# Early stages for the sample and the first 512 tokens only; attention, output and queries of the other 512 tokens among the experts' slots; one dense pair in place of two

## The chip, the cores and the metric

One core of one Trainium2 chip. The metric is device time in microseconds (us), the median of three runs. An engine's queue runs in program order and waits on semaphores: PE is TensorE (PEld its weight loads), DVE VectorE, ACT ScalarE, POOL GpSimd, SP the queue that starts most plain transfers.

## What is computed

One layer in float32 (1024 wide) over a prompt of 1024 tokens and a sample of 64 tokens with 256 cached keys and values:

```python
h   = rms(x, g_pre1) * (1 + sc1) + sh1          # sc, sh, gt: six vectors from silu(c) @ w_ada + b_ada
q, k, v, p = split(h @ w_in)                    # 4 x 512
o_a = stick_breaking(q, k_all, v_all)           # 8 heads of 64, strictly causal
o_b = multiscale_pool(p)                        # windows 2, 4, 8, 16
x   = x + gt1 * rms(concat(rms(o_a), rms(o_b)) @ w_out)
h2  = rms(x) * (1 + sc2) + sh2
x   = x + gt2 * rms(peer(h2))
```

Stick-breaking: z = q.k / 8, log_1mb = logsigmoid(-z), after = the reverse running sum of log_1mb over the keys, weight exp(logsigmoid(z) + after). PEER: h2 @ w_query gives each token eight heads of two 128-wide halves. Each half is scored against 128 keys; the best 16 of each half, then the best 16 of their 256 sums, name 16 of 16384 experts. An expert's output is softmax gate x gelu(h2 . its row of u_tab) x its row of v_tab: 128 rows of each table a token, 4 KB a row.

## The kernel before, in words

Five stages, each a block of its own, one after the other: `modulation` (L127), `projection` (L311), `attention` (L534), `output` (L1062), `experts` (L1363).

**Attention** runs four pairs of heads. A pair is 27 units: 8 for the first 512 queries (key blocks 3 to 0, two heads), 16 for the second 512 (key blocks 7 to 0), 3 for the sample. A unit is a score product on PE, logs on ACT, softplus work on DVE, the running sum on PE, an exponent on ACT, a mask or product on DVE and the value product on PE, with AHEAD = 2 units in flight and double-buffered loads of keys and values from SP. Beside it POOL scales w_out and the gains (last step L669).

**Output** takes nine tiles, the sample first, then eight of 128 tokens: squares and norms, the products with w_out (a half of 512 columns at a time into two pairs of PSUM banks, L1350), roots on ACT, scaling and newton steps on DVE, a residual add on POOL (L1295) and a second add. From the third tile on, the sample's query products (L934, 16 for each head and half) and scores (L944) are put in by a table: `heads = {2: [0], 3: [1], ..., 8: [6, 7]}`. `Find` (L882) holds the search of one head of one tile for the top 16 (16 steps on DVE and an exponent on ACT, L966); the sample's eight searches run in this stage.

**Experts.** `UNITS` are (tile n, head h), n = 0 the sample and 1 to 8 the prompt's tiles. A unit has 16 slots (8 for the sample, folded over 128 partitions), 1088 in all: slots 0 to 63 the sample, then 128 a tile. A slot is one column of experts: POOL gathers 128 rows of u_tab, one for each partition (512 KB, `gather_u`, L1569, L1573), into one of RU = 5 buffers, and DVE multiplies it with h2 and sums (L1888). After a unit's last slot ACT takes gelu (L1659) and DVE the weight. Into each slot DVE also puts one step of a search of a later unit (`target`: six units on, LAG = 2).

The v rows are `ITEMS`, 832 of them, added to PSUM by PE (`add_item`, L1979). Five tiles (0, 1, 4, 7, 8) are gathered: an item is one token's 128 rows (512 KB, `gather_v`, L1577, L1584) and four matmul instructions of 32 columns (L2010). Two pairs of tiles, PAIRS = ((2, 3), (5, 6)), are dense: 32 groups of one-hot products a tile (ACT L1720, DVE L1871, PE `make_group` L2023, ACT L1738) build a 16384 x 256 matrix G, and 128 blocks a pair then multiply it with v_tab as it lies (512 KB from SP, eight matmul instructions of 128 columns, L1990). Items use RV = 6 buffers. The order within the slots is written out by hand: `DUE` (L1404) gives how many items are done by which slot,

```python
DUE = [(0, 0), (72, 0), (192, 64), (200, 64), (504, 192), (528, 192), (716, 320), (732, 320), (890, 448), (908, 448),
       (1006, 512), (NU, 606)]
```

`BURST` (L1419) the slots of the one-hot groups, `NORM`, `FINISH`, `STORE` (L1433) a tile's end, `T_SLOT` (L1448) its transposes. All gathers go through POOL in one in-order queue: a slot's u gather, then its items. u gather s waits for DVE's dot s - 5, item v for PE's item v - 6. In the first units PE also makes the queries (L1934) and scores (L1947) of all prompt tiles, in two rounds of four tiles; SP stores the scores and ACT loads them for the search.

Of the kernel before, what the change touches and what calls it, by code (L numbers as in the profile page):

```python
# [5 lines left out]
ALU = mybir.AluOpType  # L6
# [64 lines left out]

def build(nc, A):
    with ExitStack() as outer:
# [6 lines left out]
        def sbuf(stack, name, shape, dt=F32):  # L80
            return stack.enter_context(nc.sbuf_tensor(name, shape, dt))
# [10 lines left out]
            "const": sbuf(outer, "const", [P, C_END]),  # L92
            "gains": sbuf(outer, "gains", [P, G_END]),
        }
        late = outer.enter_context(ExitStack())

        with ExitStack() as right:
            with ExitStack() as early:
                S["w_in"] = sbuf(early, "w_in_sb", [P, KC, 4 * DA])
                S["hT"] = sbuf(early, "hT", [P, KC, TOK])  # L100
                S["acol"] = sbuf(early, "acol", [P, 2, KC])
                S["bcol"] = sbuf(early, "bcol", [P, 2, KC])
                S["w_in_full"] = sem("w_in_full")
                modulation(nc, A, S)
                S["oT"] = right.enter_context(nc.sbuf_tensor("oT", [P, KC, TOK], F32, side="right"))
                projection(nc, A, S)

            S["find"] = Find(nc, S, late)
            S["w_out"] = right.enter_context(nc.sbuf_tensor("w_out_sb", [P, KC, D], F32, side="right"))
            for name in ("g1", "a2", "b2"):  # L110

                S[name] = [right.enter_context(nc.sbuf_tensor(f"{name}_{i}", [P, D], F32, side="right"))
                           for i in range(2)]
            S["w_out_full"], S["prepared"] = sem("w_out_full"), sem("prepared")
            with ExitStack() as gains_only:
                for name in ("gpost", "gpre"):
                    S[name] = gains_only.enter_context(nc.sbuf_tensor(name, [P, D], F32, side="right"))
                attention(nc, A, S)
            S["G0"] = sbuf(late, "G0", [P, NKEY * P])
            S["w_q"] = S["G0"][:, :].rearrange("p (k n) -> p k n", k=KC)  # L120
            S["keys"] = sbuf(late, "keys_sb", [P, 2 * PH, NKEY])
            S["w_q_full"] = sem("w_q_full")
            output(nc, A, S)
# [3 lines left out]
def modulation(nc, A, S):  # L127
# [10 lines left out]
    with ExitStack() as st:  # L138
        sb = lambda n, s, d=F32: st.enter_context(nc.sbuf_tensor(n, s, d))
        ada = [sb(f"ada{i}", [P, KC, CH]) for i in range(ADA)]  # L140
        c_sb = sb("c_sb", [P, KC * 2])
        ec = sb("ec", [P, KC * 2])
        silu = sb("silu", [P, KC * 2])
        mod = sb("mod", [2, NMOD * D])
        x = [sb(f"x{i}", [P, D]) for i in range(2)]
        xn = [sb(f"xn{i}", [P, D]) for i in range(2)]
        scol = sb("scol", [P, 2, KC])
        msq = sb("msq1", [P, NTILE])
        rs = sb("rs1", [P, NTILE])
        tmp = sb("tmp1", [P, NTILE])  # L150
# [44 lines left out]
        def _(act):  # L195
# [3 lines left out]
            act.dma_start(S["gains"][:, :], A["gains"][:, :]).then_inc(gains_in, 16)  # L199
# [111 lines left out]
def projection(nc, A, S):  # L311

    sem = S["sem"]
    const, gains, w_in, oT = S["const"], S["gains"], S["w_in"], S["oT"]
# [7 lines left out]
    with ExitStack() as st:  # L322
        sb = lambda n, s, d=F32: st.enter_context(nc.sbuf_tensor(n, s, d))
        ps = lambda n: st.enter_context(nc.psum_tensor(n, [P, 512], F32))
        stage = [sb(f"stage{i}", [P, 512]) for i in range(NB)]
        krow = [sb(f"krow{i}", [P, 4, P]) for i in range(2)]
        pT = sb("pT", [P, FA, PAD + SEQ])
        pTs = sb("pTs", [P, FA, PAD + DEC])
        sums = [sb(f"sums{i}", [P, PAD + SEQ]) for i in range(2)]
        w_pool = sb("w_pool_sb", [P, FA, P])  # L330
        prow = [sb(f"prow{i}", [HIST, DPOOL]) for i in range(2)]
# [53 lines left out]
        def _(act):  # L385
# [28 lines left out]
            for m, (g, r) in enumerate((g, r) for g in range(FA) for r in range(len(RANGES))):  # L414
                c0, n = RANGES[r]
                act.wait_ge(mix_done, m + 1)
                nc.scalar.activation(oT[:, FA + g, c0:c0 + n], ps_k[m % 2][:, 0:n], ACT.Copy,
                                     scale=gains[:, G_POOL + g:G_POOL + g + 1]).then_inc(mix_read, 1)
# [115 lines left out]
def attention(nc, A, S):  # L534
# [5 lines left out]


    sem = S["sem"]
    const, oT = S["const"], S["oT"]
    ntri, nones = const[:, C_NTRI:C_NTRI + P], const[:, C_NONES:C_NONES + P]
    mask = const[:, C_MASK:C_MASK + P]
    NZ, NS, NR, AHEAD = 4, 4, 3, 2
    LEAD = 4


    units = []  # L550
    for qc in range(2):
        top = 4 * qc + 3
        for kb in range(top, -1, -1):
            c0 = max(0, kb * P - qc * 512)
            for h in range(2):
                units.append(dict(h=h, bank=qc, kb=kb, c0=c0, c1=512, first=kb == top, diag=kb >= 4 * qc,
                                  last=kb == 0, opens=kb == top and h == 0, closes=kb == 0 and h == 1))
    for kb in (2, 1, 0):
        units.append(dict(h=2, bank=2, kb=kb, c0=0, c1=P, first=kb == 2, diag=kb == 2, last=kb == 0,
                          opens=kb == 2, closes=kb == 0))  # L560
    NU = len(units)
    seen = {0: 0, 1: 0, 2: 0}
    for u in units:
        if u["first"]:
            seen[u["h"]] = 0
        u["par"] = seen[u["h"]] % NR
        seen[u["h"]] += 1
    ND = sum(u["diag"] for u in units)
    for m, u in enumerate(units):
        u["nd"] = sum(v["diag"] for v in units[:m])  # L570
    PAIRS = FA
    with ExitStack() as st:
        sb = lambda n, s, d=F32: st.enter_context(nc.sbuf_tensor(n, s, d))
        ps = lambda n: st.enter_context(nc.psum_tensor(n, [P, 512], F32))
        kT = [sb(f"kT{i}", [P, SEQ]) for i in range(2)]
        kTs = [sb(f"kTs{i}", [P, 3 * P]) for i in range(2)]
        qz = [sb(f"qz{i}", [P, 2, SEQ]) for i in range(2)]
        qzs = [sb(f"qzs{i}", [P, P]) for i in range(2)]
        vz = [sb(f"vz{i}", [P, 2, NT, P]) for i in range(2)]
        vzs = [sb(f"vzs{i}", [P, 2, 3, P]) for i in range(2)]  # L580
        lt = [sb(f"lt{i}", [P, 512]) for i in range(NS)]
        spt = [sb(f"spt{i}", [P, 512]) for i in range(NS)]
        wt = [sb(f"wt{i}", [P, 512]) for i in range(NS)]
        R = [[sb(f"R{h}{i}", [P, 512]) for i in range(NR)] for h in range(3)]
        ps_z = [ps(f"ps_s{i}") for i in range(NZ)]
        ps_o = [ps(f"ps_o{i}") for i in range(3)]
        cleared = [sem(f"att_cleared{i}") for i in range(2)]
        kq_full = [sem(f"att_kq_full{i}") for i in range(2)]
        v_full = [sem(f"att_v_full{i}") for i in range(2)]
        z_done, l_done, sp_done, r_done, t_done, e_done, w_done, pv_done, o_read = (  # L590
# [1519 lines left out]
```

## Time and profile before

| what | value |
| --- | --- |
| median of 3 runs | 3728.04 us (3727.7 to 3728.31) |
| profiled execution, its own time | 3729.03 us |
| its span | 3727.2 us |
| granted TensorE clock, mean | 0.923 |
| busy share PE, DVE, POOL, ACT | 83%, 63%, 45%, 24% |
| modulation | 0 to 113 us |
| projection | 113 to 381 us |
| attention | 381 to 667 us |
| output | 667 to 898 us |
| slots, first to last dot | 909 to 3331 us |
| first and last dense block of the second pair | 2893 and 3621 us |
| end | 3727 us |

Busy shares are averages over stages with different limits. "PE busy" counts matmuls in flight, so a busy PE need not be at its peak; a DMA share of 1.0 means that the core's 16 DMA engines have packets all the time.

### The profile page before, as it was taken

The page shows a single profiled execution, that of the slowest core. Times are in us where ns is not written, and L with a number is a line of the kernel's source. Part 1 is how long each engine was busy: PE and PEld are TensorE (multiplying, and loading weights), DVE is VectorE, ACT ScalarE, POOL GpSimd, SP SyncE. Part 2 cuts the span into 40 slices and gives each one's busy share as a digit, 9 for nine tenths or more (in the row PEclk, how much of TensorE's full clock was granted, in tenths as well). Part 3 has the DMA queues.
Part 4 walks back from the last instruction along what each step waited for, and adds up shares of the span by engine and source line. Part 5 has one row for each costly group of instructions (what it writes and reads, how often), then busy time and mean ns, then how long its engine had stood idle before and what let it go on. Part 6 is the DMA issues. An engine that isn't in the chain of part 4 may idle for free.

```text
span 3727.2 us, 30960 instructions
## 1 busy us (share of the span) xinstructions
PE 3081.1 (83%) x8866; PEld 1274.8 (34%) x8866; DVE 2334.8 (63%) x6337; ACT 910.2 (24%) x2021; POOL 1660.8 (45%) x1710
## 2 busy tenths in 40 slices
PE   8999899992988865666666999966766999999998
PEld 2454455561433310022133444423223443223322
DVE  3102555296598789899998778779788875430001
ACT  1001667331221111135253000025245100000001
POOL 0000400023256667766664444447775446654445
PEclk9999999995999988787787999989997999999999
DMA  9300410314589999999998999989999999998888
GB/s 345 119 25 25 147 28 1 127 68 171 193 307 404 398 391 405 400 394 381 385 362 329 409 404 405 404 321 408 407 398 372 386 408 403 409 375 301 300 303 338
DMA packets 347355, 1132.66 MB, mean 304 GB/s; under 512 B 49478, under 2 KB 71238, under 8 KB 345002
## 3 DMA queue, kind: packets, MB, share of 16 engines
q0 software_dynamic: 239776, 872.55, 61.1%
q1 hardware_dynamic: 91280, 228.93, 16.5%
q10 hardware_dynamic: 16128, 29.22, 2.2%
q8 instruction: 68, 1.11, 0.1%
q14 instruction: 103, 0.84, 0.1%
HBM read 1099.77 MB, written 30.79 MB: 303 GB/s over the span
## 4 chain that ended last, share of the span: by engine, by line
PE 30%; DMA 20%; DVE 14%; POOL 6%; issue 5%; ACT 1%; SPq 0%; ACTq 0%; DVEq 0%; POOLq 0%
PE ps_y L1990 22%; DMA urow<-in_u_tab,idx 10%; DMA vrow<-in_v_tab,idxT 9%; DVE urow L1888 7%; POOL urow L1573 4%; PE ps_h L2010 3%; POOL vrow L1584 3%; DVE keys_sb L1871 2%; PE ps_g L2010 2%; PE ps_y L1934 1%; PE ps_y L2010 1%; DMA G<-h_d 1%; PE ps_g L2023 1%; DMA s_d<-G 1%; DVE scratch L1018 0%
## 5 line engine op out<-in xcount | busy, mean ns | idle before, releaser
L1888 DVE CUSTOM_DVE_ANT_0 urow<-urow,ps_h 128x1024 f32<-128x1024 f32 x1088 | 1323.1, 1217 | 425.1 <-DMA urow<-in_u_tab,idx 389.3
L1573 POOL DMA_INDIRECT urow<-in_u_tab,idx x1024 | 965.6, 943 | 747.7 <-DVE dots L1888 603.4
L1990 PE MATMUL ps_y<-vrow,G 128*128 128x512 f32 x2048 | 901.2, 598 | 4.3 <-issue 3.6
L1584 POOL DMA_INDIRECT vrow<-in_v_tab,idxT x576 | 542.2, 941 | 380.9 <-PE ps_y L1990 126.7
L2010 PE MATMUL ps_y<-vrow,keys_sb 128*32 128x512 f32 x1024 | 500.1, 717 | 192.9 <-DMA vrow<-in_v_tab,idxT 192.7
L1990 PEld LDWEIGHTS ps_y<-vrow,G 128*128 128x128 f32 x2048 | 385.6, 191 | 517.6 <-issue 516.7
L2023 PE MATMUL ps_g<-keys_sb 128*128 128x128 f32 x1024 | 180.8, 331 | 220.0 <-DVE keys_sb L1871 185.9
L2023 PEld LDWEIGHTS ps_g<-keys_sb 128*128 128x128 f32 x1024 | 153.3, 230 | 339.4 <-DVE keys_sb L1871 311.5
L2010 PEld LDWEIGHTS ps_y<-vrow,keys_sb 128*32 128x32 f32 x1024 | 90.9, 122 | 497.5 <-issue 283.3
L1852 DVE TENSOR_SCALAR msq<-msq 128x1 f32<-128x1 f32 (+1 forms) x9 | 1.3, 149 | 380.3 <-ACT rs L1753 380.3
L1934 PE MATMUL ps_y<-G 128*128 128x512 f32 x512 | 228.7, 603 | 0.7 <-ACT G L1787 0.7
L2010 PE MATMUL ps_g<-vrow,keys_sb 128*32 128x512 f32 x512 | 181.7, 598 | 21.9 <-DMA vrow<-in_v_tab,idxT 21.8
L508 PE MATMUL ps_z<-hT,w_in_sb 128*128 128x512 f32 (+1 forms) x576 | 190.4, 491 | 4.6 <-DVE hT L426 4.6
L1295 POOL TENSOR_TENSOR xo<-xo,ot 128x1024 f32<-128x1024 f32 (+1 forms) x9 | 21.1, 2341 | 350.2 <-DVE ot L1251 350.2
L1659 ACT ACTIVATE gelu<-dots 128x16 f32<-128x16 f32 (+1 forms) x72 | 15.5, 215 | 659.1 <-DVE dots L1888 656.5
L2010 PE MATMUL ps_h<-vrow,keys_sb 128*32 128x512 f32 x512 | 162.3, 605 | 8.3 <-DMA vrow<-in_v_tab,idxT 7.9
L1720 ACT ACTIVATE keys_sb<-iota,T 128x128 f32<-128x128 f32 x512 | 162.0, 390 | 0.4 <-issue 0.3
L1871 DVE TENSOR_SCALAR keys_sb<-iota,T 128x128 f32<-128x128 f32 x512 | 147.6, 365 | 3.3 <-PE ps_g L2023 3.3
L1738 ACT ACTIVATE G<-ps_g 128x512 f32<-128x512 f32 x128 | 76.3, 596 | 290.3 <-PE ps_g L2023 288.6
L603 POOL MEMSET kTs<- 128x384 f32 x1 | 0.4, 417 | 322.9 <-POOLq L322 322.9
L1934 PEld LDWEIGHTS ps_y<-G 128*128 128x128 f32 x512 | 97.2, 194 | 122.0 <-issue 120.9
L966 ACT ACTIVATE gexp<-gexp 128x16 f32<-128x16 f32 x72 | 15.5, 215 | 499.2 <-DVE gexp L1003 498.8
(235 smaller groups left out, 3374.1 us busy)
## 6 DMA issues: line engine op xcount, KB each, us to landing
vrow<-in_v_tab SPq DMA_DIRECT2D x256, 512.0 KB, 6.7
ada<-in_w_ada SPq DMA_DIRECT2D x12, 2048.0 KB, 12.6
urow<-in_u_tab,idx POOLq DMA_INDIRECT x1024, 8.3
vrow<-in_v_tab,idxT POOLq DMA_INDIRECT x576, 7.0
w_in_sb<-in_w_in SPq DMA_DIRECT2D x8, 1024.0 KB, 17.8
G<-in_w_query SPq DMA_DIRECT2D x8, 1024.0 KB, 14.9
s_d<-G SPq DMA_DIRECT2D x16, 512.0 KB
sc<-s_d ACTq DMA_DIRECT2D x64, 128.0 KB, 6.0
```

Source lines behind the costliest of these rows:

```text
L508: last = nc.tensor.matmul(z[:, 0:n], w_in[:, k, w0:w0 + P], hT[:, k, c0:c0 + n], start=(k == 0), stop=(k == KC - 1))
L1295: nc.gpsimd.tensor_tensor(x[0:rows, :], x[0:rows, :], ot[t % 2][0:rows, :], ALU.add).then_inc(x1_done, 1)
L1573: nc.gpsimd.indirect_dma_start(urow[s % RU][:, :], None, A["u_tab"][:, :], bass.IndirectOffsetOnAxis(ap=places[:, col:col + 1], axis=0)).t ...
L1584: nc.gpsimd.indirect_dma_start(vrow[v % RV][:, :], None, A["v_tab"][:, :], bass.IndirectOffsetOnAxis(ap=idxT[n % 2][:, t:t + 1], axis=0)). ...
L1720: own.add(nc.scalar.activation(oneB[u], iota[:, :], ACT.Abs, bias=T[:, 1, t:t + 1]))
L1738: nc.scalar.activation(G[x][:, :, GT * g:GT * (g + 1)], ps_g[:, 0:HALF].rearrange("p (t c) -> p c t", t=GT), ACT.Copy)\
L1871: nc.vector.tensor_scalar(oneA[u], iota[:, :], T[:, 0, t:t + 1], T[:, 2, t:t + 1], ALU.is_equal, ALU.mult).then_inc(a_ready, 1)
L1888: nc.vector.tensor_tensor_reduce(out=urow[s % RU][:, :], in0=urow[s % RU][:, :], in1=ps_h[:, :], scale=1.0, scalar=0.0, op0=ALU.mult, op1= ...
L1934: last = nc.tensor.matmul(ps_y[1][:, HALF * side:HALF * (side + 1)], w_q[:, k, c * P:(c + 1) * P], h2T[:, k, HALF * r:HALF * (r + 1)], sta ...
L1990: last = nc.tensor.matmul(ps_y[x][:, f], G[x][:, b, :], vrow[v % RV][:, f], start=(b == 0), stop=(b == NKEY - 1))
L2010: last = nc.tensor.matmul(sums(n)[r, f], W[:, b, 31 - a:63 - a], vrow[v % RV][:, f], start=(a == 0), stop=(a == 31), skip_group_check=True)
L2023: last = nc.tensor.matmul(ps_g[:, P * u:P * (u + 1)], oneB[u], oneA[u], start=True, stop=True, skip_group_check=True)
```

## The change

All SBUF room becomes one tensor, cut by hand (`Memory`, `Places`), so that buffers of the early stages and the slots can share places. `Attention` and `Output` become classes, whose parts the early blocks and the slots both call.

- **Attention** in its own stage keeps the units of the first 512 queries and the sample (BACK = 44 of 108). The other 64, two at a time, are put in at slots 68, 76, ... 316, a part at each slot of the eight.
- **Output** in its own stage keeps five tiles. The sample's query heads stand three to a tile in tiles 2 to 4, and two of the eight searches (heads 0 and 1) run there; the others go into the slots. Tiles 5 to 8 are put in at slots 328 to 387, a step at a slot. POOL's two adds of a tile go into its stream of gathers.
- **Queries** of tiles 1 to 4 stay at the first units; those of 5 to 8 move to the units of tile 4 (slots 448 to 575). w_out and w_query are loaded a second time, and ACT scales w_out.
- **Items.** One dense pair, (5, 6): 128 blocks. Tiles 0 to 4, 7 and 8 are gathered: 832 gathered items, 960 in all. 40 blocks run by themselves, 88 in turn with one token of tile 7 each, then 168 tokens are left.
- **Search.** A unit's search stands two units ahead of its slots (LEAD = 2). A tile's rows and weights turn together at T_SLOT.

The diff, cut to its core:

```diff
-PAIRS = ((2, 3), (5, 6))
+PAIRS = ((5, 6),)
-LAG = 2
+LEAD = 2
-    ITEMS = tokens(0) + tokens(1) + blocks(0) + tokens(4)
-    behind, last_blocks = tokens(7) + tokens(8), blocks(1)
-    ITEMS += last_blocks[:64]
-    for b in range(64):
-        ITEMS += behind[3 * b:3 * (b + 1)] + last_blocks[64 + b:65 + b]
-    ITEMS += behind[192:]
+    seventh, passing = tokens(7), blocks(0)
+    ITEMS = tokens(0) + tokens(1) + tokens(2) + tokens(3) + tokens(4) + passing[:40]
+    for b in range(88):
+        ITEMS += seventh[b:b + 1] + passing[40 + b:41 + b]
+    ITEMS += seventh[88:] + tokens(8)
...
+    DUE = [(0, 0), (74, 0), (166, 64), (198, 64), (378, 192), (382, 192), (560, 320), (594, 320), (748, 448), (752, 448),
+           (892, 576), (914, 576), (966, 616), (NU, 736)]
...
-    BURST = {2: (330, 3), 3: (459, 2), 5: (738, 2), 6: (838, 2)}
+    BURST = {5: (712, 3), 6: (840, 2)}
...
+    ATT_AT = {68 + 8 * p: att.BACK + 2 * p for p in range((att.ALL - att.BACK) // 2)}
+    A_SCORE, A_LOGS, A_SOFT, A_AFTER, A_WEIGHTS, A_FINISH, A_VALUES, A_READ = 0, 1, 3, 4, 5, 6, 7, 8
+    OUT_AT = {328 + 14 * i: NT // 2 + 1 + i for i in range(NT // 2)}
+    LATE = 4
...
-            return q + PH - LAG if LAG <= q <= LAST - PH + LAG else None
+            return q + LEAD if q + LEAD <= LAST else None
...
-    heads = {2: [0], 3: [1], 4: [2], 5: [3], 6: [4], 7: [5], 8: [6, 7]}
+    TILE = 5
+    HEADS = {(2 + h // 3, h % 3): h for h in range(PH)}
...
+            for t in range(TILE - 1):
+                scaled_branch(t)
...
+                if t == 3:
+                    find.exp_gate(act, 0, 0)
...
+            scaled_branch(TILE - 1)
+            find.exp_gate(act, 0, 1)
```

In the slots, SP's order behind the first queries' scores:

```diff
+            att.load(sp, 0)
+            att.load(sp, 1)
+            w_v = A["w_out"].rearrange("(k p) n -> p k n", p=P)
+            for k in range(KC):
+                sp.dma_start(S["w_out"][:, k, :], w_v[:, k, :]).then_inc(S["w_out_full"], 16)
+            for pair in (2, 3):
+                sp.wait_ge(att.pv_done, att.BACK + 16 * (pair - 1))
+                att.load(sp, pair)
...
+            for t in tiles:
+                out.store(sp, t)
...
+            sp.wait_ge(y_done, 2)
+            w_v = A["w_query"].rearrange("(k p) n -> p k n", p=P)
...
+            for t in range(NT // 2, NT):
+                load_h2T(t)
```

POOL's stream, and DVE's part of the output steps (on PE: norms and the first half's products at step 1, the second half's at 6; on ACT: roots at 2, 9 and 14, scaled halves at 4 and 7):

```diff
                     gather_u(s, n, width(n) * h + k)
+                    for t, step in outs(s):
+                        if step == 12:
+                            out.add_residual(pool, t)
+                        elif step == 17:
+                            out.add_second(pool, t)
                     for v in items(s):
...
+                    if step == 3:
+                        out.branch_norms(dve, own, t)
+                    elif step == 5:
+                        out.product(dve, t, 0)
+                    elif step == 8:
+                        out.product(dve, t, 1)
+                    elif step == 10:
+                        out.residual(dve, own, t)
+                    elif step == 15:
+                        out.second(dve, own, t)
```

`add_residual` waits for the tile's x and for `residual` of the same tile, `add_second` for `second`. In the slots each of `ps_a` and `ps_b` is one PSUM bank.

## Rows read from the trace of the kernel before

**Rows 1.** The page, busy time by engine, then the costliest group on DVE.

```profile
PE 3081.1 (83%) x8866; PEld 1274.8 (34%) x8866; DVE 2334.8 (63%) x6337; ACT 910.2 (24%) x2021; POOL 1660.8 (45%) x1710
...
L1888 DVE CUSTOM_DVE_ANT_0 urow<-urow,ps_h 128x1024 f32<-128x1024 f32 x1088 | 1323.1, 1217 | 425.1 <-DMA urow<-in_u_tab,idx 389.3
```

**Rows 2.** Windows: start:end, us, busy PE PEld DVE ACT POOL, PEclk, DMA share, GB/s.

```profile
381.00:667.00 286.00, 258.07 (x848) 145.05 (x848) 154.93 (x390) 198.37 (x435) 43.14 (x19) 0.95 0.21 57
667.00:898.00 231.00, 179.95 (x728) 105.31 (x728) 154.28 (x481) 58.53 (x136) 42.21 (x18) 0.88 0.25 95
...
909.00:3331.00 2422.00, 1909.37 (x5153) 757.60 (x5154) 1942.65 (x5292) 585.01 (x1284) 1394.52 (x1476) 0.90 0.98 380
```

**Rows 3.** Windows inside the slots and the tail, same columns.

```profile
1012.00:1085.00 73.00, 67.44 (x204) 33.84 (x203) 70.64 (x226) 22.07 (x34) 32.67 (x33) 0.98 0.85 272
1099.00:1352.00 253.00, 206.22 (x588) 75.48 (x589) 201.09 (x534) 46.13 (x95) 172.38 (x184) 0.93 1.02 397
1352.00:1367.00 15.00, 6.36 (x23) 3.07 (x21) 14.12 (x45) 3.87 (x8) 8.29 (x9) 0.73 1.03 410
1429.00:1549.00 120.00, 69.29 (x111) 11.30 (x109) 106.67 (x289) 13.12 (x23) 85.81 (x92) 0.80 1.02 406
...
2492.00:2644.00 152.00, 108.83 (x459) 48.55 (x460) 138.73 (x417) 88.17 (x218) 107.57 (x114) 0.92 1.02 406
...
3642.00:3710.00 68.00, 65.72 (x191) 17.15 (x192) 4.42 (x7) 5.00 (x15) 43.06 (x46) 1.00 1.01 388
```

**Rows 4.** Timeline of PE in order: start, us, engine, line, operation, tiles, count.

```profile
729.84 3.73 PE L934 MATMUL ps_tq<-g,G 128*128 128x128 f32 x32
...
749.38 3.73 PE L934 MATMUL ps_tq<-g,G 128*128 128x128 f32 x32
...
1148.29 7.13 PE L1934 MATMUL ps_y<-G 128*128 128x512 f32 x16
...
2892.92 7.66 PE L1990 MATMUL ps_y<-vrow,G 128*128 128x512 f32 x12 [3.61 <-issue]
...
3504.55 3.70 PE L1990 MATMUL ps_y<-vrow,G 128*128 128x512 f32 x8
...
3510.32 1.91 PE L2010 MATMUL ps_h<-vrow,keys_sb 128*32 128x512 f32 x4 [0.21 <-DMA vrow<-in_v_tab,idxT]
3512.15 0.70 PE L1990 MATMUL ps_y<-vrow,G 128*128 128x512 f32 x1
```

**Rows 5.** Windows in the attention and output stages, columns as in rows 2.

```profile
395.00:411.00 16.00, 16.00 (x58) 10.46 (x58) 11.65 (x37) 12.90 (x31) 0.00 (x0) 0.88 1.01 305
411.00:454.00 43.00, 43.00 (x126) 21.98 (x125) 25.51 (x52) 32.27 (x65) 27.77 (x10) 1.00 0.32 124
...
392.00:457.00 65.00, 64.03 (x200) 35.61 (x199) 39.86 (x94) 49.05 (x108) 30.68 (x11) 0.95 0.50 165
...
852.70:898.00 45.30, 1.23 (x4) 0.93 (x4) 34.90 (x115) 6.80 (x17) 11.69 (x5) 0.54 0.12 47
```

**Rows 6.** Single lines: durations ns min/median/max, first and last start.

```profile
L669 POOL TENSOR_TENSOR a<-a,gpre x2: 2349/2352/2354, 454.9 to 462.5; 128x1024 f32<-128x1024 f32 x2
...
L934 PE MATMUL ps_tq<-g,G x256: 272/275/583, 707.7 to 845.5; 128*128 128x128 f32 x128
...
L1295 POOL TENSOR_TENSOR xo<-xo,ot x9: 2332/2342/2345, 692.3 to 888.6; 128x1024 f32<-128x1024 f32 x8, 64x1024 f32<-64x1024 f32 x1
...
L1659 ACT ACT_TABLE_LOAD  x65: 1283/1283/1283, 957.6 to 3064.1; - x65
...
L1990 PE MATMUL ps_y<-vrow,G x2048: 592/593/1222, 2016.5 to 3620.5; 128*128 128x512 f32 x187
```

**Rows 7.** Windows of the u gathers alone (line 1573): busy POOL, count, clock, DMA.

```profile
1429.00:1549.00 120.00, 60.50 (x65) 0.80 1.02 406
```

**Rows 8.** The page, DMA issues: queue, count, KB each, median us to landing.

```profile
urow<-in_u_tab,idx POOLq DMA_INDIRECT x1024, 8.3
```

**Rows 9.** The chain that ended last, one piece: start, us, engine, line, count.

```profile
3049.61 48.50 PE ps_y L1990 x113
```

More of the change, by code:

```diff
@@ L124, in build @@
+        S["w_out_full"], S["prepared"], S["w_q_full"] = sem("w_out_full"), sem("prepared"), sem("w_q_full")
+        S["att"] = Attention(nc, A, S)
+        S["out"] = Output(nc, A, S)
+        attention(nc, A, S)
+        S["w_q"], S["keys"] = mem.at(G0_AT, KC, 2 * D), mem.at(KEYS_AT, 2 * PH, NKEY)
+        output(nc, A, S)
         experts(nc, A, S)
@@ L858 @@
-PAIRS = ((2, 3), (5, 6))
+            for m in range(AHEAD):
+                att.softplus(dve, own, m)
+            for m in range(N):
+                if m + AHEAD < N:
+                    att.softplus(dve, own, m + AHEAD)
+                att.finish(dve, m)
+                if m >= 4:
+                    att.read(dve, m - 4)
+            for m in range(N - 4, N):
+                att.read(dve, m)
+PAIRS = ((5, 6),)
 UNITS = [(n, h) for n in range(NT + 1) for h in range(PH)]
-LAG = 2
+LEAD = 2
@@ L1288, in _ @@
+            out.second(dve, own, TILE - 3)
+            for half in range(2):
+                out.product(dve, TILE - 1, half)
+            find.search(own, dve, 1)
+            out.second(dve, own, TILE - 2)
+            out.residual(dve, own, TILE - 1)
+            out.second(dve, own, TILE - 1)
         @block.gpsimd
         def _(pool):
-            def residual(t):
-                x, rows = xt[t % NX], tiles[t][1]
-                pool.wait_ge(x_full[t % NX], 16 * (t // NX + 1))
-                pool.wait_ge(o_scaled, t + 1)
-                nc.gpsimd.tensor_tensor(x[0:rows, :], x[0:rows, :], ot[t % 2][0:rows, :], ALU.add).then_inc(x1_done, 1)
@@ L1297, in second @@
[L1297 to L1306 removed]
+            out.add_residual(pool, 0)
+            out.add_second(pool, 0)
+            for t in range(1, TILE - 1):
+                out.add_residual(pool, t)
@@ L1307, in _, with heads @@
                 if t >= 2:
-                    second(t - 1)
-            second(NTILE - 2)
-            residual(NTILE - 1)
-            second(NTILE - 1)
+                    out.add_second(pool, t - 1)
+            out.add_second(pool, TILE - 2)
+            out.add_residual(pool, TILE - 1)
+            out.add_second(pool, TILE - 1)
         @block.tensor
         def _(pe):
+            def heads(t, place):
+                hs, hq = at(t, place)
+                if hs is not None:
+                    find.scores(pe, hs)
+                if hq is not None:
+                    find.queries(pe, hq)
@@ L1452, in experts, with attn, outs, placed @@
+    OUT_AT = {328 + 14 * i: NT // 2 + 1 + i for i in range(NT // 2)}
+    def attn(s, step):
+        m = ATT_AT.get(s - step)
+        return () if m is None else (m, m + 1)
+    def outs(s):
+        return [(t, s - s0) for s0, t in OUT_AT.items() if 0 <= s - s0 < 20]
+    LATE = 4
+    T_SLOT = {first(n + 1) + 3: n for n in range(NT)}
+    gathered = [n for n in range(NT + 1) if n not in dense]
+    def placed(n):
+        return gathered.index(n) + 1
     with ExitStack() as st:
-        sb = lambda n, s, d=F32: st.enter_context(nc.sbuf_tensor(n, s, d))
```

1498 lines of the change are left out of this document (821 added, 677 removed).

## The prediction

> **What bounds the kernel now.** I read the page first: VectorE (DVE) is busy for 63% of the span, and it stood 389 us waiting for rows of the u table [rows 1]. No engine is full over the whole, so the next view is the span cut at the stages [rows 2]: two early stages, attention 286 us and output 231 us, in which the DMA is nearly idle (57 and 95 GB/s), and the 1088 slots, 2422 us at 380 GB/s; a tail of 396 us is left behind the last slot. Cut finer, the slots show two limits [rows 3]. Where a slot has its search, a u gather and some v items, the DMA share is 1.0 and POOL starts 92 gathers in 120 us or 114 in 152 us: one transfer of 512 KB per 1.30 to 1.33 us. Where slots have no item, DVE is 94% busy and 8 slots take 15.0 us. In the dense blocks TensorE (PE) is the full engine: eight matmul instructions, 3.7 us, a block [rows 4].
>
> So the kernel is early stages without DMA, then a long stretch bound by DMA. The change shortens the first and lengthens the second: 832 gathered items for 576 and 128 blocks for 256, with the 1088 u gathers 2048 transfers for 1920.
>
> **Early stages.** Attention keeps 44 of 108 units. A pair's 27 units took 65 us, the 16 of the second query half 43 of them [rows 5]: 22 us stay, and I take 21, as the pairs now follow without a loop's edge. 4 x 21 = 84 and 11 for the first loads make 95: 191 less. Bounds: 75 (ScalarE (ACT), 12.9 busy in 16, becomes the limit) and 115 (loads of the later pairs, queued on SP behind w_out, come late). POOL's preparation of w_out and the gains began its last step at 462.5, so it ended 84 us into the stage [rows 6]; it is late next but does not bind.
>
> Output keeps 5 of 9 tiles and all the sample's query heads, now three a tile on PE, but two of the eight searches. The first query started 41 us into the stage [rows 6]; a tile with one head takes PE 19.5 us, the queries 3.7 of it, about 4.3 with its scores [rows 4]. Three tiles with 3, 3 and 2 heads take 28 + 28 + 24 = 80, with their waits 87. A new wait: ACT's copy of head 6's queries stands behind the exponent of head 0's gate, which needs most of a search on DVE; PE waits some 13 us, the last tile's second products behind it. After PE's end 45 us went by with two searches [rows 5]; with one, 28. Sum 41 + 87 + 13 + 28 = 169, 62 less (bounds 35 and 85 less). First dot: 909 - 191 - 62 = 656.
>
> **Slots**, by the new schedule, at 1.31 us a transfer (1.32 where items are densest); DVE is busy 106.7 us for 65 slots, 1.64 each [rows 3, 7].
> - 0 to 74: 32 slots took 73 us [rows 3], so 64 take 146; ten more, a start behind four transposed tiles and the first attention loads: 172.
> - 74 to 166, 64 items, attention: 156 transfers 204; with w_out's second load (4 MB at 400 GB/s, 10) and loads of keys 217. Attention's DVE work is 25.5 us per 16 units [rows 5], 102 over 256 slots, 0.40 a slot: 2.1 against the DMA's 2.3, so hidden where there are items.
> - 166 to 198 has none: DVE-bound, 32 x 2.2 = 70. Here attention is paid.
> - 198 to 328: 223 transfers 292; with loads and one finish 301. The search, two units ahead in place of six, still leaves POOL a unit of slack: nothing.
> - 328 to 389, the four tiles of output, the hardest guess. DVE gains 10 us a tile (154 us of the output stage, less eight searches of 8, over nine tiles [rows 2]). PE has one bank each for a and b, so its second products, 7 us, start after DVE's first: DVE waits 2.4. And both residual adds are put in POOL's in-order stream of gathers: at step 12 POOL waits for DVE's step 10, at 17 for 15, with only two slots' rows issued beyond the one DVE is in. Then come 2.34 us of add [rows 6], a v gather 0.9, the next u 1.2 and its landing, say 6 (median 8.3 under load [rows 8]), while DVE has work for 3.6: 7 us idle, eight times. A tile: 14 x 1.79 + 10 + 2.4 + 14 = 51; in all 217, where the transfers alone want 61 x 1.72 x 1.31 = 137.
> - 389 to 448: 101 transfers 133; w_query again, 8.4 MB, 21; h2 tiles 5: 159. SP issues these after the output's stores; behind them stand only scores and, far later, blocks.
> - 448 to 560, queries of tiles 5 to 8: before, with such queries beside the slots, a transfer took 1.375 (184 in 253 us [rows 3]): 193 x 1.37 = 264. At the start PE transposes four tiles and makes two query halves of 7.1 us [rows 4], 29 us with items waiting. Six v buffers cover 8 to 9 slots; then POOL stands, and the u gathers behind it: 18. Sum 282.
> - 560 to 594 without items 70; 594 to 752: 282 transfers 371 + 9 = 380; 752 to 905: 268 x 1.32 + 31 = 385.
> Sum 2253. First block at 656 + 2253 = 2909; before it was at 2893 [rows 4]. **The early stages' saving is used up here.** The one-hot work of two tiles fewer (DVE, ACT) is gone too, but lies under the DMA by then.
>
> **From the first block on** PE sets the pace. Before: from 2893 to 3621 [rows 4, 6] for 128 blocks and 192 tokens between them. Now 40 blocks alone, at 113 instructions in 48.5 us [rows 9] 3.43 each: 138. Then 88 times one block and one token. Tokens in a row run partly side by side; a lone one takes 1.83 until the block after it starts (3510.32 to 3512.15), a block 3.64, its 3.70 less the overlap [rows 4]: 5.47 x 88 = 481. Sum 619.
>
> The same rows bear on a rule of the Trainium skill, TensorEngine Tiling (Array Packing), section Key Properties: changing the tiling mode drains TensorE. Tokens (32 columns) and blocks (128) differ in it, so the rule speaks against this order. The row's 5.47 against twelve instructions at the 0.43 of rows 9, 5.16, agrees: 0.3 us a pair. Without the drain the sum would be 27 us less; I take the row.
>
> Then 168 tokens for 64. The end was 106 us from the last block; 104 more at 388 GB/s [rows 3], 1.35 us each, 140: 246.
>
> Span: 2909 + 619 + 246 = 3774. The profiled execution took 3729.0 with a span of 3727.2, 1.8 outside, and lies 1.0 over the median of three, 3728.0: so **3775 us**, 1.3% slower.
>
> **Rivals.**
> - *POOL's waits starve nobody* (faster). If gathers in flight cover the residual adds and the late queries, 56 and 18 us go: 3701. For it: DVE already waits 389 us for u rows [rows 1], and idle time may merely move. Against: five u buffers stay five, and the adds are in the same stream. It decides when 55 of the 74 us are not paid.
> - *The attention steps become a chain* (slower). Scores, logs and softplus stand at slots 0, 1 and 3 of a pair; if DVE waits 3 us there, 32 x 3 = 96: 3871. For it: ACT has table loads of 1.28 us [rows 6] beside two units' work. Against: scores of 1.7, a load and two units' logs (16 units cost ACT 32 us [rows 5], the logs three quarters) are 6 us, three slots 6.6. By the Trainium skill's ScalarE: Activation LUTs, section What ACT_TABLE_LOAD costs, a switch takes 2.66 us with a drain, which no row here shows; by it the 6 would be over 7, and this rival likelier.
> - *The change doesn't shorten the output stage*: the sample's chain of queries, copies and search binds it whatever the tiles: 231 less 30: 3807.
>
> **How the numbers follow.** The forecast has 0.47, POOL starving nobody 0.25, the chain 0.18, the long output 0.10. A measurement of this kernel can tell about 0.2%, 7.5 us, from no change. The second case lies under 3720 in most of its spread and the first reaches there with a little; so faster 0.25, same 0.08, slower 0.67. The range, 3680 to 3865, takes in the first rival with attention at its lower bound and the other two to near the chain's time.
>
> **What would show it.** First dot near 656 (attention 95, output 169). In slots 328 to 389 DVE waits of 7 us behind each residual add. The first block at 2900 or later, then PE full for 620 us. It is wrong if the first block comes before 2855, or if block and token take under 5 us together; if attention binds, slots 74 to 328 take over 2.6 us each.

## The result, and the profile after

The changed kernel takes **3762.45 us** (median of 4 runs, 3759.61 to 3763.87), beside 3728.18 for the kernel before: a ratio of **1.0087, 95% interval 1.0071 to 1.0103**. It is slower by 0.9%; the forecast was 3775, range 3680 to 3865.

The page of the changed kernel, its line of busy times and its costliest group, stands beside [rows 1]:

```profile
PE 2965.3 (79%) x8352; PEld 1059.7 (28%) x8352; DVE 2257.7 (60%) x6080; ACT 948.4 (25%) x1848; POOL 1903.5 (51%) x1964
...
L2129 DVE CUSTOM_DVE_ANT_0 mem<-mem,ps_h 128x1024 f32<-128x1024 f32 x1088 | 1322.9, 1216 | 574.5 <-DMA mem<-in_u_tab,idx 554.9
```

PE and DVE have less to do than before and the kernel is longer all the same: what grew is DVE's wait for u rows, from 389 to 555 us. The windows of the changed kernel, cut where attention's last value product ends and where its stretches of slots begin (columns as in [rows 2]), say where:

```profile
381.00:483.00 102.00, 88.39 (x352) 48.74 (x352) 68.92 (x175) 66.94 (x177) 38.99 (x17) 0.85 0.38 128
483.00:658.00 175.00, 119.10 (x538) 75.59 (x538) 57.22 (x167) 38.83 (x89) 28.27 (x15) 0.83 0.28 106
658.00:843.00 185.00, 141.59 (x432) 74.27 (x432) 162.68 (x518) 55.54 (x92) 73.26 (x75) 0.87 0.81 273
843.00:1054.00 211.00, 162.13 (x428) 44.09 (x428) 183.92 (x499) 119.34 (x184) 146.46 (x156) 0.90 1.02 411
...
1119.00:1415.00 296.00, 231.67 (x610) 62.73 (x610) 261.56 (x698) 176.52 (x253) 216.85 (x225) 0.93 1.02 407
1415.00:1618.00 203.00, 127.32 (x354) 43.61 (x355) 130.15 (x346) 48.96 (x91) 113.41 (x109) 0.86 0.78 294
1618.00:1772.00 154.00, 89.00 (x179) 16.81 (x177) 102.54 (x263) 13.02 (x26) 97.41 (x104) 0.90 1.02 420
1772.00:1816.00 44.00, 30.50 (x93) 12.93 (x94) 21.11 (x60) 9.35 (x18) 17.53 (x19) 0.81 0.70 269
1816.00:2068.00 252.00, 198.56 (x578) 67.59 (x577) 169.33 (x445) 34.31 (x66) 162.07 (x172) 0.93 0.96 374
...
3336.00:3503.00 167.00, 167.00 (x373) 55.10 (x375) 0.82 (x4) 2.25 (x13) 30.39 (x33) 1.00 0.59 191
3503.00:3762.00 259.00, 231.48 (x672) 60.02 (x672) 12.83 (x24) 19.55 (x59) 152.60 (x163) 0.96 0.93 347
```

The DMA column is the one to read. Where it says 1.0 the 16 DMA engines have packets all the time, and the stretch is paced by its transfers; it is 0.78 in 1415 to 1618 (slots 328 to 389, the output of tiles 5 to 8), 0.70 in 1772 to 1816 (slots 448 to 460, transposes and first late queries) and 0.59 in 3336 to 3503 (behind the last dot, blocks and lone tokens). Those three, and the last 259 us at 0.93, are what the experiments take up. In 658 to 843 and 1054 to 1119 it is 0.81 and 0.82 too, but there DVE is 88% and 96% busy. Against the steps of the prediction (slots by the start of their dots; the output stage's 169 in the prediction ends with the stage, and the 11 us from there to the first dot, 898 to 909 before, are added here):

| stretch | predicted us | measured us |
| --- | --- | --- |
| attention | 95 | 102 |
| output, to the first dot | 180 | 175 |
| slots 0 to 74 | 172 | 185 |
| slots 74 to 166, 166 to 198, 198 to 328 | 217, 70, 301 | 211, 65, 296 |
| slots 328 to 389 | 217 | 203 |
| slots 389 to 448 | 159 | 154 |
| slots 448 to 560 | 282 | 296 |
| slots 560 to 594, 594 to 752, 752 to 905 | 70, 380, 385 | 64, 369, 382 |
| first block at | 2909 | 2881 |
| 40 blocks and 88 pairs | 619 | 622 |
| behind the last block | 246 | 259 |
| span | 3774 | 3762 |

The first dot comes at 658 us for 909, and the first block at 2881 for 2893 [rows 4]: of 251 us saved in front, 12 are left there. From the first block on it is 881 us for 834: the blocks and what stands between them take 622 for 728, and the 168 tokens behind the last block, where before had 64, 259 for 106.

### The profile page after: what moved, and what is told of

Read it like the earlier page. It is cut to its first block, busy times and chain, and to the rows that moved or that the text cites. A ratio compares the mean times of both kernels' runs of the same rounds, so it can differ in the third digit from the quotient of the medians.

```text
span 3762.1 us, 28882 instructions
## 1 busy us (share of the span) xinstructions
PE 2965.3 (79%) x8352; PEld 1059.7 (28%) x8352; DVE 2257.7 (60%) x6080; ACT 948.4 (25%) x1848; POOL 1903.5 (51%) x1964
## 4 chain that ended last, share of the span: by engine, by line
PE 29%; DMA 23%; DVE 12%; POOL 10%; issue 7%; ACT 2%; SPq 0%; ACTq 0%; DVEq 0%; POOLq 0%
DMA mem<-in_u_tab,idx 14%; PE ps_y L2237 12%; DMA mem<-in_v_tab,idxT 7%; DVE mem L2129 6%; POOL mem L1726 5%; POOL mem L1742 5%; PE ps_g L2260 5%; PE ps_y L2260 3%; PE ps_h L2260 3%; PE ps_y L2184 3%; PE ps_y L1163 1%; DMA mem<-h_d 1%; PE ps_y L689 1%; DVE mem L2112 1%; DVE mem L754 0%
## 5 line engine op out<-in xcount | busy, mean ns | idle before, releaser
L2129 DVE CUSTOM_DVE_ANT_0 mem<-mem,ps_h 128x1024 f32<-128x1024 f32 x1088 | 1322.9, 1216 | 574.5 <-DMA mem<-in_u_tab,idx 554.9
L1726 POOL DMA_INDIRECT mem<-in_u_tab,idx x1088 | 1029.4, 946 | 610.2 <-DVE mem L2129 387.3
L2260 PE MATMUL ps_y<-mem 128*32 128x512 f32 x2304 | 955.3, 657 | 423.8 <-DMA mem<-in_v_tab,idxT 350.9
L1742 POOL DMA_INDIRECT mem<-in_v_tab,idxT x832 | 788.4, 948 | 593.1 <-PE ps_g L2260 266.8
L2260 PEld LDWEIGHTS ps_y<-mem 128*32 128x32 f32 x2304 | 189.3, 116 | 1107.5 <-issue 582.7
L2237 PE MATMUL ps_y<-mem 128*128 128x512 f32 x1024 | 466.3, 604 | 2.2 <-DVE mem L2099 2.2
L2237 PEld LDWEIGHTS ps_y<-mem 128*128 128x128 f32 x1024 | 188.2, 191 | 279.1 <-issue 279.1
L2260 PE MATMUL ps_g<-mem 128*32 128x512 f32 x512 | 221.1, 618 | 11.4 <-DMA mem<-in_v_tab,idxT 11.4
L2184 PE MATMUL ps_y<-mem 128*128 128x512 f32 x512 | 228.7, 603 | 1.4 <-ACT mem L2006 1.4
L550 PE MATMUL ps_z<-mem 128*128 128x512 f32 (+1 forms) x576 | 190.4, 491 | 4.6 <-DVE mem L468 4.6
L2260 PE MATMUL ps_h<-mem 128*32 128x512 f32 x512 | 178.6, 596 | 6.0 <-DMA mem<-in_v_tab,idxT 5.2
L2184 PEld LDWEIGHTS ps_y<-mem 128*128 128x128 f32 x512 | 97.3, 194 | 122.0 <-issue 119.9
L996 ACT ACTIVATE mem<-mem 128x16 f32<-128x16 f32 x72 | 15.3, 213 | 420.9 <-DVE mem L1033 420.5
```

The lines of the kernel that those rows point to most:

```text
L550: last = nc.tensor.matmul(z[:, 0:n], w_in[:, k, w0:w0 + P], hT[:, k, c0:c0 + n], start=(k == 0), stop=(k == KC - 1))
L1726: nc.gpsimd.indirect_dma_start(urow[s % RU][:, :], None, A["u_tab"][:, :], bass.IndirectOffsetOnAxis(ap=places[:, col:col + 1], axis=0)).t ...
L1742: nc.gpsimd.indirect_dma_start(vrow[v % RV][:, :], None, A["v_tab"][:, :], bass.IndirectOffsetOnAxis(ap=idxT[n % 2][:, t:t + 1], axis=0)). ...
L2129: nc.vector.tensor_tensor_reduce(out=urow[s % RU][:, :], in0=urow[s % RU][:, :], in1=ps_h[:, :], scale=1.0, scalar=0.0, op0=ALU.mult, op1= ...
L2184: last = nc.tensor.matmul(ps_y[1][:, HALF * side:HALF * (side + 1)], w_q[:, k, c * P:(c + 1) * P], h2T[:, k, :], start=(k == 0), stop=(k = ...
L2237: last = nc.tensor.matmul(ps_y[x][:, f], G[x][:, b, :], vrow[v % RV][:, f], start=(b == 0), stop=(b == NKEY - 1))
```

## The experiments

Each run is the changed kernel with one edit, timed against the kernel before on the same chip, so the ratios compare with 1.0087. "Us less" is the difference of the two ratios times 3728; with intervals of 0.09 to 0.17% on either side up to 8 us of it are uncertain.

**Adds off POOL's queue.** In slots 328 to 389 the waits of the changed kernel are (engine, its line, what it waited for, us, times, longest):

```profile
DVE mem L2129 <- DMA mem<-in_u_tab,idx: 60.8, 28, 8.0
...
POOL mem L1262 <- DVE mem L1242: 36.7, 4, 10.4
POOL mem L1268 <- DVE mem L1253: 22.7, 4, 6.2
```

and a piece of its chain of waits (start, us, what) shows one of the eight turns:

```profile
1490.70 1.29 DVE mem L1242
1492.13 2.35 POOL mem L1262
...
1494.63 0.95 POOL mem L1726
...
1499.60 5.99 DMA mem<-in_u_tab,idx
1505.61 1.23 DVE mem L2129 x2
```

POOL stands for DVE's residual, adds, issues the gathers it has held back, and DVE then stands for their rows. The edit:

```diff
-                        if step == 12:
-                            out.add_residual(pool, t)
-                        elif step == 17:
-                            out.add_second(pool, t)
...
+                    elif step == 12:
+                        out.add_residual(dve, t, nc.vector)
...
+                    elif step == 17:
+                        out.add_second(dve, t, nc.vector)
```

> The two adds of output tiles 5 to 8 (2.35 us each on POOL) go from POOL's stream of gathers to DVE, at the same steps 12 and 17. Theory (POOL's waits for DVE hold back the gathers, and DVE then stands for the rows): slots 328 to 389, 203 us in the changed kernel, fall to 155 to 168 us, the 61 us of DVE's waits for u rows there to under 25, and the kernel comes to 3722 us, 35 to 45 less. Rival (POOL's waits starve nobody, the idle time only moves): slots 328 to 389 stay above 190 us and the kernel at 3752 or more, as DVE has eight adds more.

Measured 0.9945 (0.9933 to 0.9958), 53 us less, more than the 35 to 45 expected. The window of slots 328 to 389, and DVE's wait for u rows in it:

```profile
1414.00:1567.00 153.00, 119.30 (x356) 44.24 (x356) 132.97 (x353) 48.95 (x91) 103.59 (x101) 0.89 0.98 385
```
```profile
DVE mem L2128 <- DMA mem<-in_u_tab,idx: 4.3, 6, 1.1
```

50 us of the 53 are in this stretch, whose DMA share went from 0.78 to 0.98: DVE does eight adds of 1.21 us more and is done earlier. The rival that POOL's waits starve nobody is out.

**Late queries in halves.** In slots 448 to 560 the longest of the changed kernel's waits on POOL is for PE, the next 15.0 us of DVE for ACT behind the same transposes and queries:

```profile
POOL mem L1742 <- PE ps_y L2260: 61.7, 16, 19.4
...
DVE idxT L2066 <- ACT mem L1849: 15.0, 1, 15.0
```

The edit, on PE and likewise on ACT:

```diff
                     queries(z, 0)
-                    if h:
-                        scores(z - 1)
-                    queries(z, 1)
+                    if n == 0:
+                        if h:
+                            scores(z - 1)
+                        queries(z, 1)
...
+                    if n == LATE and k == TOPK // 2:
+                        if h:
+                            scores(z - 1)
+                        queries(z, 1)
```

> In the units of tile 4 the second half of a head's queries and the scores of the head before go from the start of the unit to its slot 8, so that PE is away from the items for 7 us twice in place of 17 us once. Theory (six v buffers do not cover the long absence, POOL stands in its one queue and DVE behind it): slots 448 to 560, 296 us in the changed kernel, fall to about 275, and the kernel comes to 3741 us. Rival (the time there is what PE and the DMA have to do, whatever the order): within 5 us of 3762.

Measured 0.9994 (0.9985 to 1.0003), 35 us less, where some 20 were expected. The window of the same slots, and POOL's wait for PE in it:

```profile
1775.00:2041.00 266.00, 219.10 (x670) 79.13 (x670) 190.19 (x506) 43.31 (x83) 180.17 (x192) 0.97 1.00 402
```
```profile
POOL mem L1742 <- PE ps_y L2265: 20.3, 8, 13.7
```

296 us have become 266, at a full DMA, and POOL's waits for PE 20 us for 62. The same work of PE, cut in two, is bridged by the six v buffers but for one wait of 13.7 us.

**Head 6's queries before the exponent.** In the output stage the changed kernel's PE waits

```profile
PE ps_s L970 <- ACT mem L979: 12.5, 3, 11.5
```

ACT and PE in order of time show what stands before the copy (L979): the exponent of head 0's gate (L996), and then the square of a tile's residual (L1188), which waits for POOL's residual add.

```profile
595.56 0.21 ACT L996 ACTIVATE mem<-mem 128x16 f32<-128x16 f32 x1 [6.92 <-DVE mem L1033]
604.28 1.06 ACT L1188 ACTIVATE mem<-mem 128x1024 f32<-128x1024 f32 x1 [8.50 <-POOL mem L1262]
606.16 0.38 ACT L979 ACTIVATE mem<-ps_tq 128x256 f32<-128x256 f32 x1
606.58 1.22 PE L970 MATMUL ps_s<-mem 128*128 128x128 f32 x4 [11.51 <-ACT mem L979]
```

PE stands from 595.1 on, and the exponent is done at 595.8. So nearly all of the 11.5 us is the square, not the exponent: POOL's add waits for DVE's residual, which stands behind the whole search on DVE. The edit puts the copy before both.

```diff
-                take(t, 0)
+                if t != TILE - 1:
+                    take(t, 0)
...
                 if t == 3:
+                    take(TILE - 1, 0)
                     find.exp_gate(act, 0, 0)
```

> In the output stage ACT copies head 6's queries and head 5's scores before the exponent of head 0's gate, and not behind it; nothing else. Theory (the wait named in the prediction): PE's idle time of 11.5 us before the scores at line 970 goes, the last tile's products and all behind them come some 10 us earlier, the first dot at 648 for 658 us and the kernel 10 us below the changed one, 1.006 of before. Rival (the stage ends with DVE's searches, PE's wait is hidden): the first dot stays at 655 to 659.

Measured 1.0046 (1.0033 to 1.0059), 15 us less; the first dot stands at 639 us, where the runs without this edit have it between 652 and 659. Of the wait 1.2 us are left. PE's last scores end at 601 for 620 and the first dot follows 38 us behind them in both: the stage waits for PE, not for DVE's searches. Of the 19 us some 10 are the wait and 2 the products behind it, which ran at a granted clock of 0.5 (the lower of its two levels, 1.2 GHz) up to 610 us, after PE had stood: the 32 of a head take 5.08 us there and 3.74 here. The other 7 are not the edit's: the first queries start at 516.5 for 523.7, since attention had ended earlier (see the early stages below).

**Four blocks, four tokens.** The pairs of the changed kernel, in PE's timeline, are as the prediction had them: 5.46 us from token to token.

```profile
3021.81 1.90 PE L2260 MATMUL ps_g<-mem 128*32 128x512 f32 x4
3023.64 3.70 PE L2237 MATMUL ps_y<-mem 128*128 128x512 f32 x8
3027.27 1.90 PE L2260 MATMUL ps_g<-mem 128*32 128x512 f32 x4
```

```diff
-    for b in range(88):
-        ITEMS += seventh[b:b + 1] + passing[40 + b:41 + b]
+    for b in range(0, 88, 4):
+        ITEMS += seventh[b:b + 4] + passing[40 + b:44 + b]
```

> The 88 pairs of one block and one token become 22 groups of four tokens and four blocks; nothing else. Theory (what costs is the lone token and the change between tokens and blocks): a group takes 4 x 3.43 and 4 x 1.16 and 0.3, 18.7 us, for the 21.8 of four pairs. In the slots the DMA then binds, 242 transfers at 1.31, some 9 us less; behind the last dot 28 pairs at 0.8 less, 22: the kernel comes to 3732 us. Rival (a token costs PE 1.9 us wherever it stands): within 5 us of 3762.

Measured 0.9895 (0.9881 to 0.9910), 72 us less, more than twice the 30 expected. PE's timeline of this run:

```profile
3395.00 1.94 PE L2260 MATMUL ps_g<-mem 128*32 128x512 f32 x16
3396.87 14.00 PE L2237 MATMUL ps_y<-mem 128*128 128x512 f32 x32
```

Four tokens (16 instructions) take 1.94 us, one takes 1.90. A group of eight items is 15.8 us for the 21.8 of four pairs; the 1.16 a token behind the expectation was wrong. With PE no longer in the way, slots 966 to 1087 take 305 us for 324 at a full DMA, and from the last dot to the end it is 369 for 427 (416 to 427 in the runs whose edit lies before the slots from 905 on).

**Which tokens run side by side?** Two runs differ in the order of the tokens alone: three of a group in three different 32-column parts, or all three in the same.

```diff
+    for b in range(0, 84, 3):
+        ITEMS += seventh[b:b + 3] + passing[40 + b:43 + b]
+    ITEMS += seventh[84:88] + passing[124:] + seventh[88:] + tokens(8)
...
+    turned = [(7, 3 * i + g, a) for i in range(7) for a in range(4) for g in range(3)]
+    for b in range(0, 84, 3):
+        ITEMS += turned[b:b + 3] + passing[40 + b:43 + b]
```

> The 88 pairs become 28 groups of three tokens and three blocks, and one of four and four; the three tokens of a group belong to three of the four 32-column parts of PE. Theory (instructions of different column parts run side by side): the tokens of a group that has its rows take PE about 1.9 us together, a group about 12.3 us (3 x 3.43 and 1.9 and 0.1).

> As the run threes, but the tokens are taken in another order, so that the three of a group belong to the same 32-column part. Theory (side by side needs different parts): the three tokens run one behind the other, 12 instructions at about 0.43, 5.2 us, and a group takes about 15.6 us. Rival (a row of tokens is fast because it is a row, fewer changes between tokens and blocks): 12.3 us as in threes.

PE's timeline, first of the run with different parts (3697.75 us, one run), then of that with the same part (3732.35, one run):

```profile
3354.53 10.57 PE L2237 MATMUL ps_y<-mem 128*128 128x512 f32 x24
3365.02 1.93 PE L2260 MATMUL ps_g<-mem 128*32 128x512 f32 x12
```
```profile
3343.82 10.57 PE L2238 MATMUL ps_y<-mem 128*128 128x512 f32 x24
3354.32 5.34 PE L2261 MATMUL ps_g<-mem 128*32 128x512 f32 x12
```

1.93 us against 5.34 for the same twelve instructions, with the same blocks before and after: what makes a row of tokens fast is that they belong to different parts of PE, not that they stand in a row. By the Trainium skill, TensorEngine Tiling (Array Packing), section Key Properties, different tiles of a tiling mode can load weights and multiply in parallel; the two rows agree.

**Another order of the last 256 items.**

```diff
+    ITEMS = tokens(0) + tokens(1) + tokens(2) + tokens(3) + tokens(4) + passing[:113]
+    for b in range(15):
+        ITEMS += seventh[8 * b:8 * (b + 1)] + passing[113 + b:114 + b]
...
-           (892, 576), (914, 576), (966, 616), (NU, 736)]
+           (892, 576), (914, 576), (NU, 689)]
```

> The order of the last 256 items alone: 113 of the 128 blocks stand within the slots 914 to 1087, and behind them 15 times eight tokens and a block, then the other 136 tokens. Theory (in the changed kernel PE and DMA take turns as the limit behind slot 905): the 183 slots take 388 us, at which PE (113 x 3.43) and DMA (296 transfers at 1.31) are both full, and the rest 385 and some 15 for the end, together about 785 for the 880 us of the changed kernel: 3665 us. Rival (the sum of PE's work binds whatever its order): over 3740 us.

Measured 1.0002 (0.9989 to 1.0014): 32 us less, a third of what was expected. Its windows from slot 966 on:

```profile
3012.00:3257.00 245.00, 245.00 (x572) 108.49 (x571) 191.40 (x467) 16.92 (x24) 110.70 (x118) 1.00 1.02 412
3257.00:3289.00 32.00, 32.00 (x80) 14.00 (x82) 0.95 (x4) 0.79 (x5) 4.70 (x5) 1.00 0.46 148
3289.00:3523.00 234.00, 194.13 (x600) 53.75 (x594) 0.00 (x0) 6.31 (x30) 112.67 (x120) 0.98 0.85 301
```

The first half of the theory held: the slots 905 to 1087 took 367 us, PE and DMA both full. Behind them it failed: PE was some nine blocks late (32 us in which hardly a gather could start), and 135 items took 234 us, 1.73 each, at a DMA share of 0.85. Behind the last dot POOL waits 200 us in all for PE to give back a buffer, and PE 49 us for rows, with neither PE nor the DMA full. Whether order or number of buffers holds this mix was not run; the next run is on the tokens alone at the end.

**Eight buffers in the tail.** In the last 259 us of the changed kernel POOL's waits are

```profile
POOL mem L1742 <- PE ps_h L2260: 55.2, 108, 1.9
POOL mem L1742 <- PE ps_g L2260: 23.2, 25, 4.5
```

133 waits for 163 gathers: each waits for PE to give back a buffer. Some 0.3 us of each stand between gathers that wait for nothing too, so that about 38 of the 78 us are the buffers' (an estimate from these rows).

```diff
-            kind = ("b" if n is None else "v", v % RV)
+            i = held[v] = v % RV if v < V0 else (v - V0) % (RV + 2)
...
+        vrow = vrow + urow[3:5]
```

> The changed kernel, whose last 156 tokens use eight buffers in turn: the six of the v rows and two of the five u buffers, which no dot needs any more. Theory (a token of the tail takes 1.48 us, where the prediction said 1.35, because POOL waits for PE to give back one of six buffers): 1.31 a token, as in the slots, where the DMA is full: some 25 us less, the kernel at 0.67% under the changed one, 1.002 of before. Rival (PE's tokens or the DMA hold 1.48): within 5 us of the changed kernel.

Measured 1.0031 (1.0020 to 1.0042), 21 us less. A window of the changed kernel's tail, then of this run's:

```profile
3530.00:3730.00 200.00, 191.62 (x554) 49.50 (x551) 3.20 (x6) 10.25 (x40) 129.01 (x138) 0.99 0.98 369
```
```profile
3500.00:3700.00 200.00, 193.91 (x597) 53.09 (x595) 9.60 (x18) 14.18 (x51) 143.66 (x154) 1.00 1.02 412
```

154 gathers in 200 us, 1.30 each at a full DMA, where the changed kernel has 138, 1.45 each at 0.98.

**More work for DVE under attention.**

```diff
                     att.finish(dve, m)
+                    own.link(nc.vector.tensor_tensor(spare, const[:, 0:HALF], const[:, 0:HALF], ALU.mult))
```

> The changed kernel with one DVE operation more for each of the 64 attention units in the slots: a product of 128 x 512 constants into a place that nobody reads (0.68 us, and DVE waits for its end before it goes on). Together some 48 us of DVE between slots 68 and 328. Theory (attention is hidden where items stand, since the DMA is full there, and paid only in slots 166 to 198, which have none): those 32 slots, four pairs, take 6 to 8 us more, the others under 10 together, and the kernel comes 6 to 18 us above the changed one, 1.010 to 1.014 of before. Rival (attention's steps are a chain on DVE that sets the pace of all its slots): 40 us and more, over 1.019 of before.

Measured 1.0130 (1.0113 to 1.0147), 16 us more. The operation and its times (ns):

```profile
L2074 DVE TENSOR_TENSOR mem<-const x64: 667/683/731, 838.8 to 1410.7; 128x512 f32<-128x512 f32 x64
```

Slots 166 to 198 took 70.6 us for 65.2, slots 74 to 166 216.3 for 211.1 and 198 to 328 301.2 for 296.1. 64 times 0.68 is 44 us. The four pairs without items paid their eight operations in full. The other 28 pairs, 38 us of work, paid at most 10: runs without this edit have 209 to 217 us in slots 74 to 166, so the 5 there are not clear of the spread, and 296 to 298 in slots 198 to 328, so 3 to 5 there are. Attention's DVE work is hidden for the most part where items stand, and no chain sets the pace.

**All together.** The first four edits of this section (adds, late queries, head 6, groups of four) and the due time at the last slot at 790 for 736, which puts nearly all groups into the slots; then the same with eight buffers.

```diff
-           (892, 576), (914, 576), (966, 616), (NU, 736)]
+           (892, 576), (914, 576), (966, 616), (NU, 790)]
```

> Together: the adds on DVE, the queries in halves, the earlier copy of head 6's queries, groups of four tokens and four blocks, and the due time at the last slot at 790 in place of 736, so that nearly all groups stand within the slots. Theory (the four losses stand in different stretches and add): 50, 30, 10 and 70 less as far as measured, and 35 more because the slots behind 966 are then bound by the DMA alone (296 transfers at 1.29, 382 us) and 168 tokens at 1.47 are left, 254 with the end: 3565 us, 0.956 of before. Rival (one loss hides another): above 3620.

> The run best with the ring of eight buffers in the tail. Theory: some 25 us less than best, 0.954 of before. Rival: 0.961 as best.

Measured **0.9608** (0.9596 to 0.9621), 3584.96 us, and **0.9535** (0.9516 to 0.9555), 3554.13 us. In the first of them slots 966 to 1087 took 382 us with 172 items, the DMA full, as expected; behind the last dot 267 were left, 13 more than expected, at a DMA share of 0.93:

```profile
2920.00:3304.00 384.00, 351.18 (x1044) 142.79 (x1046) 193.47 (x468) 21.14 (x48) 195.37 (x208) 1.00 1.01 402
3304.00:3571.00 267.00, 244.31 (x722) 65.57 (x714) 13.08 (x25) 20.24 (x63) 157.24 (x168) 0.98 0.93 352
```

Alone the four edits gave 53, 35, 15 and 72 us, 175 together; the expectation had 160 for them and 35 for the due time, 195, and 179 came. The profiled execution (3572.63 us) is 12 us below the median. In it the stretches fell against the changed kernel's by 15 us to the first dot, 49 in slots 328 to 389, 31 in slots 448 to 560 and 103 behind slot 905, where groups of four alone had 80: the losses lie in different stretches and add there, and the due time, which was not run alone, brought some 23. What that run's other executions lose against it stands in no trace. Eight buffers gave 27 more. Both runs are faster than either kernel, by 3.9% and 4.7% against the one before.

## Why the prediction was right

**The balance.** It was forecast that 251 us gained in front would be used up by the first block, and that the end would be longer. Both happened: 12 us left there (16 short in the forecast), 47 lost behind (31). The forecast span was 12 us above the measured one, from terms that missed by up to 14 us, both ways; the misses of the table make some 110 us without their signs, so that they cancel to 12 is luck. None of its signs of being wrong came: the first block not before 2855 us, block and token not under 5 us, slots 74 to 328 at 2.25 us each and not over 2.6.

**POOL's waits** were the hardest guess: 7 us, eight times. The trace has 60.8 us of DVE waiting in that stretch, and 50 us went with the adds. The mechanism is shown, and its price, 56 in the sum, was near. The term missed by 14 us: 6 are this price, and 8 the rest of the stretch, put at 161 and measured as 153 in the run with the adds on DVE. Its 1.79 us a slot stands in none of the rows, which have 1.64 [rows 3, 7].

**The late queries** were mis-sized the other way, 282 for 296: the sum had 18 us for PE's long absence and a dearer transfer besides; 30 us went with the halves. DVE's 15 us of waiting for ACT, behind the transposes, were not in it; 9.3 of them stay with the halves.

**The early stages.** The first dot, 658 for 656, hides two misses. Attention's last value product ends at 482.5 us, so the stage took 102 for 95: the first scores start 6 us into it and not 11, but a pair takes 24 us and not 21. In the profiled runs the four pairs take 95 to 96 us where the mean granted clock in them was 0.85 to 0.87, and 90 to 92 where it was 0.90 to 0.94; this trace is one of the first kind (0.85), and 21 a pair was too low for either. The first dot follows attention's last value product by 176 to 178 us in all nine runs without the edit on head 6, so that this is also why it varies between 652 and 659. Output to the first dot took 175 for 180, its pieces near the forecast: the first query 40 us into the stage for 41, from there to PE's end 96 for 100, from PE's end to the first dot 38 for 28 and 11. The wait for head 6 is 11.5 us for 13, but the step behind that price was wrong: not the exponent of head 0's gate held ACT, but the square behind it, which waited 8.5 us for POOL's residual add. The rival that output is not shortened is out: it asked for 212 us to the first dot.

**Slots 0 to 74** took 13 us more than forecast. DVE has two waits there that the row taken for the rate, the second 32 slots of before [rows 3], did not hold: 9.1 us for the first gelu, and 7.3 for the first logs of attention.

**Attention in the slots** was forecast as hidden where items stand. DVE waits 5.0 us in all for ACT's logs in slots 74 to 328; the rival of a chain asked for 96. It is out, and the run with more work agrees.

**Block and token** at 5.47 us measured 5.46, and the 619 for them 622. But the sentence that a lone token is dear because tokens in a row "run partly side by side" was half read: they run fully side by side, up to four of them, if they belong to different parts. In the trace of before, between the two rows shown in [rows 4], stands this line, two tokens in the time of one:

```profile
3508.19 1.92 PE L2010 MATMUL ps_h<-vrow,keys_sb 128*32 128x512 f32 x8
```

The change between the two kinds is a side issue: 0.3 us a round trip beyond 0.43 for each instruction, as the prediction had it, or 0.13 if the token is counted to its end, 1.90 us, and the block at 3.43. The run with three different parts has the same 0.13: its round of 12.35 us is 3 x 3.43, 1.93 and 0.13. By the Trainium skill, TensorEngine Tiling (Array Packing), section Key Properties, changing the tiling mode drains TensorE; the 0.3 may be that, which no run here tells apart from a token's own end.

**The tail** is the term that failed by its mechanism: 104 more tokens at 1.35, the DMA's rate, where the changed kernel has 1.45 in the window shown; 246 us were forecast and 259 measured. Its trace is the highest of the nine profiled runs with these 168 tokens and six buffers: 248 to 259 us behind the last block, 1.41 to 1.47 a gather. The two with eight buffers have 232 and 234 us, 1.29 and 1.30 a gather. The row was right and was read by the wrong column: 388 GB/s over 68 us [rows 3] includes loads and stores, while POOL's count in it, 46 gathers in 68 us, is 1.48 each. What holds the tail is the ring of six buffers, as those with eight show.

## What to carry to other kernels

An engine that issues transfers from one in-order queue should hold no work that waits for another engine: eight adds of 2.3 us cost 50. Work that is put between transfers cost next to nothing here once it was cut to what the buffers bridge: halving PE's 17 us of absence gave 30 us. Items that use a quarter of PE each should be queued in fours, one for each quarter; that alone gave 1.9%.

## What the runs showed of the hardware that was not expected

Four tokens of 4 instructions in four 32-column parts take 1.94 us, one alone 1.90, and three in the same part 5.34. With one gather of 512 KB after the other and hardly anything else, six buffers give one per 1.41 to 1.47 us (nine profiled runs) and eight one per 1.29 to 1.30 (two). A gather's median time to landing in these tails is 6.1 us with six buffers and 7.4 with eight.
